# Write-back of the up-projection weights moved from the second tile to the first

### What does this kernel compute?

```python
for i in range(DEPTH):                       # DEPTH = 1
    t = token_mixer(h, w_in[i], ...)         # pooling + 8-head block-causal attention
    h = layer_norm(ALPHA * h + t, ln1_g[i], ln1_b[i])
    f = conv_ffn(h, w_ffn_up[i], ...)        # below; D_FF = 2816
    h = layer_norm(ALPHA * h + f, ln2_g[i], ln2_b[i])
...
def conv_ffn(h, w_up, conv_w, conv_b, w_down):
    a = h @ w_up                             # 1024 -> 2 * 2816
    c = causal depthwise convolution of a, width 3, + conv_b
    gate, up = jnp.split(c, 2, axis=-1)
    return (jax.nn.silu(gate) * up) @ w_down
```

### What was edited?

The tile in which a unit is written back is 0 for all units; it was 1 for the 22 units of the up-projection. `from_input` follows from it: a unit is loaded with the cast in tiles up to that one, and from the copy afterwards. So the up units are cast once and not twice (22 casting loads become plain ones in the second tile), and their 22 write-backs come in the first tile.

```diff
 def from_input(key):
 
     return key[0] <= write_back_at(key[2])
 
 
 def write_back_at(u):
 
-    return 1 if U_UP <= u < U_DN else 0
+    return 0
```

### What did one profiled run look like?

The page is one execution under the profiler, slowest core; times in us unless marked ns, Lnnn a source line. Parts: engine busy times, 40 slices in busy tenths (PEclk is TensorE's granted clock), DMA queues, the critical chain, the costliest instruction groups (busy, mean ns, idle before and its releaser), DMA issues.

```text
span 2671.9 us, 42167 instructions; the slowest of 8 cores (2652.8 to 2671.9 us)
## 1 busy us (share of the span) xinstructions
PE 2349.4 (88%) x11008; PEld 993.8 (37%) x11008; DVE 1787.6 (67%) x2499; ACT 1477.8 (55%) x2914; POOL 269.2 (10%) x528
## 2 busy tenths in 40 slices
PE   2689998997998899997999979999799998999796
PEld 1234443442444333443334423344233443333342
DVE  6756887777767875777656865468743678223786
ACT  1542654265725576266853668536688255886151
POOL 2101331110110010100101001010000100000100
PEclk9779998998999999998999989999899998999898
DMA  8846787788564434643545535455344543332542
GB/s 210 209 84 168 137 170 210 220 187 225 163 204 142 131 119 144 211 153 106 144 158 178 163 102 147 129 188 168 103 136 125 189 143 114 105 99 79 181 150 87
DMA packets 133199, 406.04 MB, mean 152 GB/s; under 512 B 15456, under 2 KB 22880, under 8 KB 132976
## 3 DMA queue, kind: packets, MB, share of 16 engines
q1 hardware_dynamic: 97280, 280.01, 33.6%
q0 software_dynamic: 32064, 115.78, 18.2%
q10 hardware_dynamic: 3632, 7.56, 1.0%
HBM read 368.86 MB, written 75.76 MB: 166 GB/s over the span
## 4 chain that ended last, share of the span: by engine, by line
PE 52%; DVE 21%; issue 12%; ACT 8%; DMA 5%; POOL 1%; DVEq 1%; ACTq 0%; POOLq 0%; SPq 0%
PE ps L371 19%; PE ps L521 9%; PE ps L628 9%; DVE sb_cc L1121 8%; PE ps L541 8%; ACT sb_pt L786 5%; DVE sb_cc L1124 5%; PE ps L585 4%; DMA sb_wslot<-wts 3%; DVE sb_rec L1049 2%; PE ps L612 2%; DMA wtb<-sb_wslot 1%; PE ps L383 1%; DVE sb_cn L965 1%; DVE sb_arena L1138 1%
## 5 line engine op out<-in xcount | busy, mean ns | idle before, releaser
L786 ACT ACTIVATE sb_pt<-ps 128x512 bf16<-128x512 f32 (+3 forms) x1216 | 677.2, 562 | 144.4 <-PE ps L521 98.0
L612 PE MATMUL ps<-sb_hTh,sb_wslot 128*128 128x512 bf16 x2816 | 620.1, 381 | 15.8 <-DMA sb_wslot<-wts 13.1
L628 PE MATMUL ps<-sb_wslot,sb_arena 128*128 128x512 bf16 x1408 | 504.0, 391 | 31.7 <-DVE sb_cc L1124 27.5
L1049 DVE RECIPROCAL sb_rec<-ps 64x512 f32<-64x512 f32 x64 | 215.0, 3359 | 364.0 <-PE ps L541 362.6
L371 PE MATMUL ps<-sb_hTx,sb_wslot 128*128 128x512 bf16 (+1 forms) x1664 | 407.3, 395 | 23.9 <-ACT sb_hTx L696 20.3
L612 PEld LDWEIGHTS ps<-sb_hTh,sb_wslot 128*128 128x128 bf16 x2816 | 274.3, 98 | 352.8 <-issue 34.6
L521 PE MATMUL ps<-sb_qa,sb_kslot 96*128 96x512 bf16 x896 | 350.3, 391 | 39.0 <-ACT sb_pt L786 24.8
L831 ACT ACTIVATE sb_cc<-ps,sb_consts 128x512 f32<-128x512 f32 x352 | 272.7, 775 | 135.4 <-DVE sb_arena L1138 95.7
L541 PE MATMUL ps<-sb_pt,sb_kslot 128*128 128x512 bf16 x896 | 346.1, 386 | 0.0
L1121 DVE SCALAR_TENSOR_TENSOR sb_cc<-ps,sb_consts,sb_cc 128x511 f32<-128x511 f32 x352 | 262.7, 746 | 40.3 <-ACT sb_cc L831 40.0
L1124 DVE SCALAR_TENSOR_TENSOR sb_cc<-ps,sb_consts,sb_cc 128x510 f32<-128x510 f32 x352 | 263.3, 748 | 38.0 <-DVE sb_cc L1121 1.8
(11 more groups left out here) (154 smaller groups left out, 2329.4 us busy)
## 6 DMA issues: line engine op xcount, KB each, us to landing
sb_wslot<-wtb SPq DMA_DIRECT2D x356, 512.0 KB, 3.9
sb_wslot<-wts POOLq DMA_DIRECT2D x76, 512.0 KB, 13.0
wtb<-sb_wslot SPq DMA_DIRECT2D x54, 512.0 KB, 9.0
sb_kslot<-kvv SPq DMA_DIRECT2D x96, 256.0 KB, 4.5
sb_kslot<-kvk SPq DMA_DIRECT2D x96, 192.0 KB, 3.3
out<-sb_htm POOLq DMA_DIRECT2D x32, 512.0 KB, 5.9
res<-sb_xr POOLq DMA_DIRECT2D x28, 512.0 KB, 4.8
sb_htm<-res POOLq DMA_DIRECT2D x28, 512.0 KB, 7.6
```

Source lines behind the costliest of these rows:

```text
L612: ins = pe.matmul(ps[b][:, :], lhsT=wu[:, kc * 256 + br * 128:kc * 256 + (br + 1) * 128], rhs=hTh[:, kc * T:(kc + 1) * T], start=kc == 0, ...
L628: ins = pe.matmul(ps[b][:, :], lhsT=arena[:, kc * T + s * 128:kc * T + (s + 1) * 128], rhs=wd[kc // 4][:, (kc % 4) * 512:(kc % 4 + 1) * 51 ...
L786: act.activation(out=p[0:M, n0:Tt], in_=ps[2 + k % 2][0:M, n0:Tt], func=AF.Exp, scale=ATTN_SCALE).then_inc(*S.up("act_exped", sig))
L1049: dve.reciprocal(out=rec[0:64, 0:Tt], in_=o[64:128, 0:Tt]).then_inc(*S.up("dve_attn", ("rec", j, h)))
```

### What were the times without the change?

| what | before |
|---|---|
| time, median of 3 runs | 2677.36 us (2671.06 to 2854.41) |
| time of the profiled execution, its span on core 1 | 2673.42 us, 2671.9 us |
| spans of the 8 cores | 2652.8 to 2671.9 us |
| granted TensorE clock, mean of the cores | 0.940 to 0.945 |
| busy: PE, DVE, ACT, POOL | 2349.4, 1787.6, 1477.8, 269.2 us |
| HBM read, written by core 1 | 368.86 MB, 75.76 MB |
| casting loads of weights (`sb_wslot<-wts`) of 512 KB | 76, median 13.0 us from issue to landing |
| write-backs (`wtb<-sb_wslot`) of 512 KB | 54, median 9.0 us |
| plain loads (`sb_wslot<-wtb`) of 512 KB | 356, median 3.9 us |
| DVE, the two convolution steps of a block (L1121, L1124) | mean 746 and 748 ns, 352 times each |

### What was expected?

VectorE was taken to pace tile 0, and the slots' cast and write-back chain tile 1. +14 - 8 gave about +6 us, less 2 us for HBM reads, so +4 us: 2681 us, range 2662 to 2698 us.

### Faster or slower?

The kernel now needs 0.89% more time.

The change made the kernel slower: 2705.32 us median (2688.58 to 2903.03) against 2677.03 us (2671.06 to 2854.41), six runs of each. The ratio is 1.0089, 95% interval 1.0053 to 1.0125, so about 24 us more. (Executions in which the cores of a whole die show a lower clock make the highest figures of both; the ratio leaves them out, and the four others of the changed kernel have a median of 2699.1 us.) The profiled execution took 2708.46 us, its span is 2706.8 us, on core 4.

What follows compares the result with a forecast made beforehand.

Steps and rivals of the forecast that it cites:

- The first tile's up-projection, forecast at 107 to 119 us, +14 us: Tile 0's up-projection: taking over the write-backs should raise its 99 us to 107 to 119 us, +14 us in the sum.
- a slot's cycle of cast and write: Tile 0's up-projection: 27 us less crowded, 35 us with full engines; over six slots 4.5 to 5.9 us a unit against VectorE's 4.
- that discount: Tile 0: full slots at the start and idle queues around the next tile's front soften the slot cycle, as in tile 1.
- The second tile, forecast at 6 to 10 us less: Tile 1's up-projection: without casts and writes it runs like tile 2, 6 to 10 us less, 8 in the sum.
- the 98 us of the forecast: Tile 1's up-projection before the change, estimated at about 98 us including its first two units, against 91 in tile 2.
- the estimate of 12 us for its first two units: Tile 1's up-projection: its first two units estimated at 12 us ahead of the last 20 units' 86 us.
- The 2 us for 22 MB less read from HBM: Whole kernel: 22 MB less read from HBM gives back perhaps 2 us.
- The rival of 2666 us, that the writes fit beside the casts: Tile 0 has less other traffic and loses nothing, tile 1 keeps 8 to 12 us; 2666 us, no separate chance given.

### Why was the prediction wrong?

The forecast had the way right (slower, by 4 us) and the size wrong: the kernel became 24 us slower, and 2705.32 us lies above the range of 2662 to 2698 us. The main cause of the slowdown is the 11.5 MB of write-backs that now go through DMA engines already busy all the time with the first tile's casts. In the first tile's up-projection the casts, nearly alone, kept the core's DMA engines at a share of 1.0 from 300 to 360 us; with the writes among them that stage went from 98.4 to 122.8 us (mean of 8 cores), and with the writes left out and everything else of the change kept it was 98.4 us again and the kernel level with before (ratio 0.999, interval 0.9973 to 1.0007).

- **The first tile's up-projection, forecast at 107 to 119 us, +14 us.** This is the step that failed: it measured 122.8 us, +24.4 us. The forecast took a slot's cycle of cast and write, 27 to 35 us over six slots, or 4.5 to 5.9 us for a unit, which is 99 to 130 us for the 22 units. It kept well below the upper end because slots start full and the queues stand idle for a while, as in the second tile. The stage measured 5.6 us for a unit, near the 5.9 us of full engines, so that discount was too large. The chain is there in the trace after the change, with a write of 25.9 us and a cast of 27.2 us on it. But it is long mainly because the engines are busy with other transfers: the same bytes written from a tile that no slot waits for cost 18.1 us (116.6 us for the stage), while holding the slots with writes of 16 KB, which took 8.9 us to land, cost 5.0 us (103.4 us).
- **The likeness of the two stages.** Before the change the second tile's up-projection issued 19 casts of 512 KB and 20 write-backs (core 4, 530 to 639 us) and took 107.7 us. After the change the first tile's issued 23 casts beside 20 write-backs (core 4, 259 to 388 us), as the down-projection's units behind it are cast too in that tile. A cast took the engines an estimated 3.1 us before the change (80.6% of 101 us for 13.79 MB of its queue, or 5.9 us for a MB), so four more are an estimated 12 us, which would bring 107.7 to about 120 us. That this is the difference is argued from the two traces, not tested.
- **What a sum of queue time gives.** From 259 to 360 us on core 4 before the change the queues had the 16 engines busy for 83.9% of 101 us, 85 us, which leaves 16 us idle, nearly all of it in the first third, while the slots were full and the next tile's front ran. In the run whose writes held no slot a write took the engines 1.7 us, so 22 of them take 37 us. If all the idle time is filled, the stage grows by 21 us, and if none is, by 37 us. It grew by 17 to 30 us, by core. The sum gives the size and no more than that. With half of the up units written back in the first tile it says 3 to 19 us, where 12.5 us were measured; with the 22 writes replaced by copies of the same size inside SBUF, at 1.5 us each, it says 17 to 33 us, where 9.4 us were measured. In that last run the casts took less of the engines too, 5.1 us for a MB (63.0% of 102 us for 12.68 MB) against 5.9 us before.
- **The second tile, forecast at 6 to 10 us less.** Its up-projection had lasted 107.7 us and not the 98 us of the forecast, as it began at 541.5 us on core 1, earlier than the estimate of 12 us for its first two units. It fell by 16.2 us to 91.5 us. But 11.9 us came back in the down-projection behind it. VectorE's last product of the up-projection (L1138) started 4.9 us after TensorE's last up matmul before the change, as the weights had come late, and 15.1 us after it once they came in time (mean of 8 cores), the same 15.2 us as in the third tile. So 10.3 us of the return are TensorE's lead over VectorE, which the down-projection has to wait out. The net of the two stages, 4.3 us of mean, is below what was forecast.
- **The 2 us for 22 MB less read from HBM.** The amount was wrong: plain loads of half the size take the casts' place, and the read bytes fell by 11.5 MB (368.86 to 357.32). The kernel without the writes was faster by 0.1% in all, no more than the second tile's gain. No run shows a gain from this term.
- **The rival of 2666 us, that the writes fit beside the casts.** They don't: 22 of them cost the stage 24.4 us, and 11 of them 12.5 us.
- **The slowest core.** The forecast added stages of one core. The mean of the cores rose by 17.6 us in the profiled execution, the slowest by 34.9 (2671.9 to 2706.8), and that execution is the slowest of its kind: over the four executions after the change that enter the ratio the mean of the cores is 2679.8 and the slowest 2697.2 us, over 17 of the kernel before it is 2661.5 and 2671.9 us. So some 18 us of the loss are in the mean and 7 us in a wider spread of the cores. In the profiled one, core 4 lost 6.7 us more than most others in the second tile's down-projection, where its chain holds an 11.3 us wait for a load of `x` and its granted clock was 0.74 from 720 to 740 us. One core of the kernel without the writes lost 7 us in the same stage, so this scatter isn't the writes' alone, and what sets it stays open.

The two queues share the engines, which the traces show as casts that land later with nothing of their own to wait for: on core 4 their median landing was 12.6 us with hardly a write beside them, 16.1 us beside the write-backs, 21.3 us beside the writes that hold no slot. The Trainium skill, "DMA: Bandwidth & Descriptors", section "Queues, rings and completion order", says that each DMA engine goes round robin between the queues that have work, packet by packet. The trace agrees in that both queues have their share in one stretch (61.8% and 25.5% of the engines with the writes that hold no slot); the turn by packets no row here shows.

Whether the core's engines or HBM ran out is not settled; the runs give each a part: copies that stay inside SBUF cost the stage 9.4 us, and the same bytes written to HBM, with no slot held in either, 18.1 us. From 300 to 320 us on core 4 before the change, with hardly anything but casts under way, 167 GB/s landed in bf16, so that twice as much was read in float32, 334 GB/s. The Trainium skill, "HBM Reference", section "Specifications (TRN2)", gives about 358 GB/s as a core's share when both cores of a domain stream; the trace lies close under it. By that figure 11.5 MB of writes are an estimated 32 us of a core's share.

### What carries over to other kernels?

A DMA share of 1.0 behind compute engines that never wait is not slack: it is balance. A transfer added there costs time, here 1.1 us of the stage for each write-back of 512 KB (24.4 us over 22) and 0.4 us for each copy inside SBUF (9.4 us over 22), while the transfer it replaces may have stood where a later stage hid most of it. Add up queue time (bytes, or share times stretch) for a stage before following the chain of waits through it; the chain shows long DMAs, not why they are long. Such a sum gives the size only, as what is added can change what the others take. Before one stage's cost is carried over to another, count the transfers of each kind in both. A starved stage can also lend time to the next one, so price a cure over both stages, and over all cores where the slowest one counts.

### What did the runs show of the hardware?

- In a kernel in which the first tile's 22 write-backs were replaced by copies inside SBUF, held back by a wait and then issued all at once, 20 us of core 4 moved 402 GB/s at a DMA share of 1.01, most of it copies (11 issued in the window, with 4 write-backs at its end). The casts of the kernel before landed 167 GB/s at a share of 1.03. The row with the copies:

```profile
380.00:400.00 20.00, 20.00 (x97) 8.61 (x96) 13.47 (x13) 13.57 (x33) 0.00 (x0) 1.00 1.01 402
```

- A load that stands in order behind others on its queue costs its consumers. In that kernel SyncE's queue stood at a wait until 365.0 us and then issued five copies; the first load of past keys, 96 KB, came behind them at 369.7 us and landed in 4.1 us, and TensorE waited 16.6 us for it.

```profile
PE ps L526 <- DMA sb_kslot<-kvk: 16.6, 1, 16.6
```

- A write-back of 16 KB took 8.9 us to land beside the casts (median of 19), and one of 512 KB 13.0 us (median of 21, core 4, the first tile's up-projection in both).

- The same program took 116 to 117 us on three cores and 125 to 128 us on five in the same stage of the same execution, with nothing between. No run here explains the two groups.
